# GpSimd makes the low weight halves of the late expert units, and VectorE's one-hot rows move ahead in its queue

## The chip, the cores and the metric

One core of one Trainium2 chip. The metric is device time in microseconds (us); the kernel before takes 1877.83 us, the median of three runs (1876.46 to 1878.59).

## The reference

Two transformer blocks over 256 tokens of width 1024, in float32. The stage that matters is the expert layer of the first block. Each token has eight heads, each head picks 16 of 128x128 experts, and an expert is a row of `u_tab` and a row of `v_tab`:

```python
def expert_chunk(args):
    hx, ix, gx = args
    u = u_tab[ix]
    act = jax.nn.gelu(jnp.einsum('chkd,cd->chk', u, hx).astype(jnp.float32))
    vv = v_tab[ix]
    return jnp.einsum('chk,chkd->cd', (gx * act).astype(vv.dtype), vv)
```

## The kernel before

The weights come as a stream of units, each 128 partitions x 2048 float32 (1 MB), through a ring of four slots that SyncE's queue loads. A float32 product is made of three passes of a faster type: ScalarE rounds a unit into its high half (`split_hi`, line 304), an engine subtracts it from the unit, which gives the low half (`split_lo`, VectorE, line 310; `gpsimd`, line 1834, for some units), and TensorE multiplies high by high, high by low and low by high (`unit_T_split`, line 347). A unit has two blocks, each with 16 matmuls of the high half and then 8 of the low half, so TensorE can begin a unit with the high half alone and waits at the 17th matmul for the low one (`k.lo_ready`).

The expert layer doesn't gather rows: it computes all 16384 experts densely, and multiplies by a gate matrix G that is zero for the experts not chosen. There are 64 up-units (F to F+63, F being the first) and then 64 down-units. The first 20 up-units (`EARLY_R`) are done while VectorE still searches for the top 16. The 44 late ones, 20 to 63, are interleaved by `up_turns` with 64 groups of four tokens: turns 0 to 64, with a late unit j at about two turns of every three (unit 40 at turn 30, 41 at 31, 42 at 33, 43 at 34, and so on). Each engine works through its own queue in the order in which it is written:

- TensorE, at turn g: the unit of the turn (it needs its high and low half, and that unit j-2 has been joined), then `spread` of group g (line 1677), which needs VectorE's one-hot rows of group g.
- ScalarE, at a turn with unit j: `gelu(j-1)` (line 1776), `split_hi` of unit j+1, and at every turn `copy(g-1)` (line 1783), which waits for VectorE's `multiply(g-1)`.
- VectorE, at a turn with unit j: `combine(j-1)` (lines 1983 and 1985), which joins the activations of the last unit with G, then `split_lo` of unit j+1, then at every turn `multiply(g-1)` (line 1972), then `heat(g+1)` (lines 1958 and 1961), which makes the one-hot rows of group g+1 and may begin once TensorE has spread group g-1.
- GpSimd makes low halves in the query projection and for up-units 0 to 11 (`POOL_R`), and has nothing to do in the late units.

`heat` is four `tensor_scalar` instructions, whose input and output lie in SBUF, and one `tensor_tensor` with two inputs in SBUF. `combine` and `multiply` read PSUM and at most one tensor in SBUF. GpSimd's low half is a `tensor_tensor` with two inputs in SBUF.

Of the kernel before, what the change touches and what calls it, by code (L numbers as in the profile page):

```python
# [177 lines left out]
def carve(k, at, *dims):  # L178

    n = int(np.prod(dims))  # L180
    assert at + n <= k.ARENA, (at, n)
    v = k.arena[:, at:at + n]
    if len(dims) == 1:
        return v
    names = "abcd"[:len(dims)]
    return v.rearrange(f"p ({' '.join(names)}) -> p {' '.join(names)}",
                       **{x: d for x, d in zip(names[1:], dims[1:])})


class Layout:  # L190
# [5 lines left out]
    def take(self, *dims):  # L196
        v = carve(self.k, self.at, *dims)
        self.at += int(np.prod(dims))
        return v
# [93 lines left out]
def plain(ap):  # L293

    return ap.bitcast(F32)
# [11 lines left out]
def split_lo(k, dve, u, turn=0):  # L307

    dve.wait_ge(k.hi_ready, turn + (u - k.whole_units + 1))
    dve.tensor_tensor(k.ring_lo[:, u % RING, :], k.ring[:, u % RING, :], plain(k.w_hi[:, u % 2, :]), ALU.subtract).then_inc(k.lo_ready, 1)  # L310
# [339 lines left out]
def over(ap, n):  # L650

    return ap.rearrange("p (a s) -> p a s", a=1).to_broadcast([P, n, ap.shape[1]])
# [885 lines left out]
PAIRS = 64  # L1538
EARLY_R, GROUP_T = 20, 4
GROUPS = S // GROUP_T  # L1540
POOL_R = 12
# [4 lines left out]
def up_turns():  # L1546


    n = PAIRS - EARLY_R
    return {round(i * GROUPS / (n - 1)): EARLY_R + i for i in range(n)}  # L1550
# [13 lines left out]
def peer(k, begin, seam):  # L1564
# [3 lines left out]
    F, Q = U["peer"], U["peer_q"]  # L1568
# [36 lines left out]
    def split_unit(j):  # L1605


        return F + j

    up_at = up_turns()  # L1610
# [216 lines left out]
                seam.squares(act, dh, tt)  # L1827

    def gpsimd(pool):
        for u in range(Q + 2, F + POOL_R):  # L1830
            n = u - k.whole_units
            pool.wait_ge(k.hi_ready, n + 1)
            pool.wait_ge(k.lo_ready, n)
            pool.tensor_tensor(k.ring_lo[:, u % RING, :], k.ring[:, u % RING, :], plain(k.w_hi[:, u % 2, :]),  # L1834
                               ALU.subtract).then_inc(k.lo_ready, 1)

    def vector(dve):
# [113 lines left out]
        def heat(g):  # L1951


            if g >= 2:
                dve.wait_ge(spread_mm, g - 1)
            for n in range(GROUP_T):
                i1, gate = (slotsT[:, c, g * GROUP_T + n:g * GROUP_T + n + 1] for c in (0, 2))
                dve.tensor_scalar(hot[:, g % 2, 0, n, :], k.iota, i1, gate, ALU.is_equal, ALU.mult)  # L1958
            i2 = slotsT[:, 1, g * GROUP_T:(g + 1) * GROUP_T].rearrange("p (t n) -> p t n", n=1)\
                .to_broadcast([P, GROUP_T, KEYS])  # L1960
            dve.tensor_tensor(hot[:, g % 2, 1, :, :], over(k.iota, GROUP_T), i2, ALU.is_equal)\
               .then_inc(hot_ready, 1)

        def multiply(g):


            dve.wait_ge(spread_mm, g + 1)
            if present(g) > EARLY_R:
                dve.wait_ge(combined, present(g) - EARLY_R)
            c = 2 * present(g)  # L1970
            at = slots_of(k.G, g * GROUP_T)[:, 0:c, :]
            dve.tensor_tensor(at, at, bank[g][:, :].rearrange("p (t n) -> p n t", t=GROUP_T)[:, 0:c, :],  # L1972
                              ALU.mult).then_inc(multiplied, 1)

        def combine(j, g):


            t = g * GROUP_T
            dve.wait_ge(gelu_out, j + 1)
            act, at = halves(ps[j % 2][:, :]), k.G[:, 2 * j:2 * j + 2, :]  # L1980
            if t:
                dve.wait_ge(spread_out, g)
                last = dve.tensor_tensor(at[:, :, 0:t], at[:, :, 0:t], act[:, :, 0:t], ALU.mult)
            if t < S:
                last = dve.tensor_copy(at[:, :, t:], act[:, :, t:])
            last.then_inc(combined, 1)
# [2 lines left out]
        dve.wait_ge(k.unit_done, F)  # L1989
        heat(0)  # L1990
        for g in range(GROUPS + 1):
            if g in up_at and up_at[g] > EARLY_R:
                combine(up_at[g] - 1, max(g - 1, 0))
                split_lo(k, dve, split_unit(up_at[g] + 1))
            if g >= 1:
                multiply(g - 1)
            if g + 1 < GROUPS:
                heat(g + 1)
        take = lambda d, at: dve.tensor_tensor(weighted_lo[:, d % 2], k.G[:, at, :], plain(weighted_hi[:, d % 2]),  # L1999
                                               ALU.subtract).then_inc(weighted_ready, 1)  # L2000
        dve.wait_ge(weighted_round, 1)
# [3 lines left out]
        def body(d, i):  # L2005
            if d == PAIRS - 1:
                return
            dve.wait_ge(weighted_round, i * 4 + (d + 2))
            take(d + 1, bass.ds(i * 8 + 2 * (d + 1), 2))
            split_lo(k, dve, split_unit(PAIRS + d + 1), turn=i * 4)  # L2010

        downs(dve, body)
        dve.wait_ge(k.x_here, 16)
        dve.wait_ge(k.g_here, 16)
        for dh in range(2):
            for tt in range(TT):
# [3 lines left out]
                else:  # L2020
# [5 lines left out]
                   .then_inc(seam.weighed, 1)  # L2026

    return Stage(sync=sync, tensor=tensor, scalar=scalar, vector=vector, gpsimd=gpsimd)


# [1780 lines left out]
```

## Time and profile before

| what | value |
|---|---|
| median of three runs | 1877.83 us |
| span of the profiled execution | 1874.2 us |
| TensorE busy | 97% of the span |
| VectorE busy | 70% |
| ScalarE busy | 49% |
| GpSimd busy | 6% |
| the stretch of the late units | about 480 to 783 us |

The time of an engine is the time its instructions took; TensorE's matmuls are pipelined, so its busy share says that it had work, not that it ran at its peak. The profiled execution's span is 3.6 us under the median of the runs. Read first which engine never waits in a stretch, then by how much the others' results are ready ahead of it.

### The profile page before, as it was taken

The numbers are of one execution on the slowest core, as the hardware profiler recorded it, in microseconds if no ns is written. First come the engines' busy times: TensorE is split into PE (matmuls) and PEld (weight loads), VectorE is DVE, ScalarE is ACT, GpSimd is POOL, SyncE is SP. The second block draws the span as 40 slices with busy tenths as digits, with TensorE's granted clock in tenths as the row PEclk, the third lists the DMA queues.
The fourth block names the chain that finished last, engine by engine and source line by source line (L and its number), as shares of the span: only waits on it lengthen the run. The fifth ranks groups of instructions, "written<-read, shape, count | busy, mean of one in ns | idle before, by whom it ended". The sixth has DMA issues, their size and how long they took to land.

```text
span 1874.2 us, 30697 instructions
## 1 busy us (share of the span) xinstructions
PE 1824.1 (97%) x12639; PEld 1677.6 (90%) x12639; DVE 1305.0 (70%) x2098; ACT 922.9 (49%) x1238; POOL 116.3 (6%) x75
## 2 busy tenths in 40 slices
PE   7999899999999999999999999999999999989998
PEld 7999899999999999988888888888888889878887
DVE  5567875999788888755555557887577445757744
ACT  6447635444344343444444445766455343546533
POOL 0000002670000000000000000030000000100000
PEclk9999999999999999999999999997999999989999
DMA  6444345454444443465555553421155456625543
GB/s 236 162 159 161 132 180 204 168 188 170 153 155 147 146 158 137 160 232 193 189 200 186 195 197 124 148 83 64 65 183 179 178 200 221 175 96 206 186 169 145
DMA packets 44757, 310.66 MB, mean 166 GB/s; under 512 B 5182, under 2 KB 5694, under 8 KB 8160
## 3 DMA queue, kind: packets, MB, share of 16 engines
q1 hardware_dynamic: 42592, 303.58, 44.9%
q0 software_dynamic: 1472, 4.86, 1.4%
q8 instruction: 86, 1.41, 0.3%
q10 hardware_dynamic: 576, 0.55, 0.1%
q14 instruction: 31, 0.25, 0.0%
HBM read 306.84 MB, written 2.13 MB: 165 GB/s over the span
## 4 chain that ended last, share of the span: by engine, by line
PE 69%; DVE 12%; ACT 2%; issue 1%; POOL 0%; ACTq 0%; DVEq 0%
PE bank L347 20%; PE bank L1706 18%; PE bank L3034 9%; PE bank L358 6%; PE bank L362 3%; PE bank L1677 3%; PE bank L3293 2%; DVE s_arena L1846 1%; DVE s_ring_lo L310 1%; PE bank L446 1%; PE bank L2659 1%; DVE s_arena L1843 1%; DVE s_arena L1889 1%; DVE s_arena L2121 1%; PE bank L2597 1%
## 5 line engine op out<-in xcount | busy, mean ns | idle before, releaser
L310 DVE TENSOR_TENSOR s_ring_lo<-s_ring,s_w_hi 128x2048 fp32r<-128x2048 f32 x227 | 519.7, 2290 | 173.1 <-ACT s_w_hi L304 168.6
L304 ACT ACTIVATE s_w_hi<-s_ring 128x2048 fp32r<-128x2048 f32 x244 | 465.8, 1909 | 132.1 <-PE bank L347 42.3
L347 PE MATMUL bank<-s_h_r,s_w_hi 128*128 128x256 f32 x3072 | 405.2, 285 | 0.3 <-DVE s_arena L3522 0.3
L347 PEld LDWEIGHTS bank<-s_h_r,s_w_hi 128*128 128x128 f32 x3072 | 381.7, 192 | 4.8 <-issue 3.6
L1706 PE MATMUL bank<-s_w_hi,s_h_r 128*128 128x512 f32 x1008 | 238.8, 389 | 0.3 <-issue 0.3
L1706 PEld LDWEIGHTS bank<-s_w_hi,s_h_r 128*128 128x128 f32 x1008 | 189.2, 188 | 39.6 <-issue 0.4
L347 PE MATMUL bank<-s_h_r,s_ring_lo 128*128 128x256 f32 x1536 | 215.7, 283 | 1.4 <-DVE s_ring_lo L310 1.4
L347 PEld LDWEIGHTS bank<-s_h_r,s_ring_lo 128*128 128x128 f32 x1536 | 198.1, 192 | 1.8 <-DVE s_ring_lo L310 1.8
L1806 ACT ACTIVATE s_h_r<-s_arena 128x512 fp32r (+1 forms) x64 | 40.4, 632 | 184.6 <-PE bank L1706 184.6
L3006 DVE TENSOR_TENSOR s_ring_lo<-s_ring,s_spare_r 128x2048 fp32r<-128x2048 f32 x32 | 73.1, 2291 | 78.6 <-ACT s_spare_r L2992 78.6
L1706 PE MATMUL bank<-s_ring_lo,s_h_r 128*128 128x512 f32 x504 | 124.5, 389 | 0.0
L358 PE MATMUL bank<-s_h_r,s_w_hi 128*128 128x512 f32 x480 | 120.4, 393 | 0.0
L3034 PE MATMUL bank<-s_spare_r,s_mid_r 128*128 128x512 f32 x512 | 119.8, 390 | 0.0
L3034 PEld LDWEIGHTS bank<-s_spare_r,s_mid_r 128*128 128x128 f32 x512 | 95.7, 188 | 20.6 <-ACT s_spare_r L2992 0.5
L1706 PEld LDWEIGHTS bank<-s_ring_lo,s_h_r 128*128 128x128 f32 x504 | 94.6, 188 | 19.6
L1999 DVE TENSOR_TENSOR s_h_r<-s_arena,s_h_r 128x512 fp32r<-128x512 f32 x64 | 44.3, 692 | 90.8 <-ACT s_h_r L1806 90.8
L1783 ACT ACTIVATE s_arena<-bank 128x344 f32<-128x344 f32 (+31 forms) x64 | 20.5, 321 | 173.7 <-DVE s_arena L1972 173.7
L2992 ACT ACTIVATE s_spare_r<-s_ring 128x2048 fp32r<-128x2048 f32 x32 | 61.1, 1915 | 88.8 <-DMA s_ring<-weights 88.8
L1834 POOL TENSOR_TENSOR s_ring_lo<-s_ring,s_w_hi 128x2048 fp32r<-128x2048 f32 x18 | 83.3, 4630 | 335.8 <-ACT s_w_hi L304 335.8
L358 PEld LDWEIGHTS bank<-s_h_r,s_w_hi 128*128 128x128 f32 x480 | 86.3, 189 | 15.6
L1958 DVE TENSOR_SCALAR s_hT<-s_consts,s_slots 128x128 f32<-128x128 f32 x256 | 71.1, 342 | 0.0
L362 PEld LDWEIGHTS bank<-s_h_r,s_ring_lo 128*128 128x128 f32 x480 | 65.3, 190 | 5.8 <-DVE s_ring_lo L310 1.3
(464 smaller groups left out, 2501.3 us busy)
## 6 DMA issues: line engine op xcount, KB each, us to landing
s_ring<-weights SPq DMA_DIRECT2D x282, 1024.0 KB, 4.8
s_arena<-bias_by_distance POOLq DMA_DIRECT2D x12, 384.0 KB, 7.9
s_arena<-mem SPq DMA_DIRECT2D x1, 1024.0 KB, 5.7
s_x<-x SPq DMA_DIRECT2D x1, 1024.0 KB, 13.4
x_away<-s_x SPq DMA_DIRECT2D x1, 1024.0 KB, 7.9
s_arena<-sub_keys SPq DMA_DIRECT2D x1, 1024.0 KB, 11.0
s_arena<-x_away SPq DMA_DIRECT2D x1, 1024.0 KB, 8.4
out<-s_x SPq DMA_DIRECT2D x2, 512.0 KB, 2.6
```

The source lines that it names most:

```text
L304: act.activation(k.w_hi[:, u % 2, :], k.ring[:, u % RING, :], ACT.Copy).then_inc(k.hi_ready, 1)
L310: dve.tensor_tensor(k.ring_lo[:, u % RING, :], k.ring[:, u % RING, :], plain(k.w_hi[:, u % 2, :]), ALU.subtract).then_inc(k.lo_ready, 1)
L347: last = pe.matmul(out[:, nb * S:(nb + 1) * S], w[:, c, nb * P:(nb + 1) * P], h[:, c, :], start=(n == 0 and c == 0), stop=(n == 2 and c == 7))
L358: pe.matmul(banks[nb][:, :], hi[:, c, nb * P:(nb + 1) * P], h_both[:, :, c, :], start=(c == 0), stop=False)
L362: last = pe.matmul(banks[nb][:, 0:S], lo[:, c, nb * P:(nb + 1) * P], h_hi[:, c, :], start=False, stop=(c == 7))
L1677: last = pe.matmul(bank[g][:, n * KEYS:(n + 1) * KEYS], hot[:, g % 2, 0, n, :], hot[:, g % 2, 1, n, :], start=True, stop=True)
L1706: last = pe.matmul(ps[4 + 2 * tt + dh][:, :], g[:, b, tt * P:(tt + 1) * P], w[:, b, dh * 512:(dh + 1) * 512], start=(d == 0 and n == 0 and ...
L1834: pool.tensor_tensor(k.ring_lo[:, u % RING, :], k.ring[:, u % RING, :], plain(k.w_hi[:, u % 2, :]), ALU.subtract).then_inc(k.lo_ready, 1)
L1958: dve.tensor_scalar(hot[:, g % 2, 0, n, :], k.iota, i1, gate, ALU.is_equal, ALU.mult)
L2992: act.activation(wide_hi[:, u % RING], slot(k, u), ACT.Copy).then_inc(k.hi_ready, 1)
L3006: dve.tensor_tensor(lo, w, plain(wide_hi[:, u % RING]), ALU.subtract).then_inc(k.lo_ready, 1)
L3034: last = pe.matmul(ps[4 + 2 * pair + tt][:, :], m[:, 8 * q + c, tt * P:(tt + 1) * P], w[:, c, at, :], start=(q == 0 and n == 0 and c == 0) ...
```

## The change

There are three edits. GpSimd's list of low halves gets the units F+22 to F+64 (43 units: the late up-units from 22 on, and the first down-unit); VectorE's `split_lo` of these units is taken out. At each turn VectorE's `heat(g+1)` comes first, ahead of `combine` and `multiply`. In the down loop VectorE waits for GpSimd's last low half before its first own one.

```diff
     def gpsimd(pool):
-        for u in range(Q + 2, F + POOL_R):
+        for u in (*range(Q + 2, F + POOL_R), *range(F + EARLY_R + 2, F + PAIRS + 1)):
             n = u - k.whole_units
             pool.wait_ge(k.hi_ready, n + 1)
             pool.wait_ge(k.lo_ready, n)
@@
         heat(0)
         for g in range(GROUPS + 1):
+            if g + 1 < GROUPS:
+                heat(g + 1)
             if g in up_at and up_at[g] > EARLY_R:
                 combine(up_at[g] - 1, max(g - 1, 0))
-                split_lo(k, dve, split_unit(up_at[g] + 1))
             if g >= 1:
                 multiply(g - 1)
-            if g + 1 < GROUPS:
-                heat(g + 1)
@@
             take(d + 1, bass.ds(i * 8 + 2 * (d + 1), 2))
+            if d == 0:
+                dve.wait_ge(k.lo_ready, F + PAIRS + 1 - k.whole_units)
             split_lo(k, dve, split_unit(PAIRS + d + 1), turn=i * 4)
```

## Rows read from the trace of the kernel before

**Rows 1.** The page's busy times: us, share of span, instructions (in the page's first lines).
```profile
PE 1824.1 (97%) x12639; PEld 1677.6 (90%) x12639; DVE 1305.0 (70%) x2098; ACT 922.9 (49%) x1238; POOL 116.3 (6%) x75
```
**Rows 2.** Busy times by stretch, late units: length, engines, granted clock, DMA share, GB/s.
```profile
482.00:782.00 300.00, 300.00 (x2540) 300.00 (x2539) 254.49 (x501) 119.52 (x149) 0.00 (x0) 1.00 0.41 149
```
**Rows 3.** Chain that ended last, one lap of the late units: start, us, engine, line.
```profile
642.99 5.75 PE bank L347 x48
648.75 0.89 PE bank L1677 x8
...
657.18 5.75 PE bank L347 x48
```
**Rows 4.** TensorE's one wait from 478 to 791 us: us in total, times, longest.
```profile
PE bank L1706 <- issue: 0.3, 1, 0.3
```
**Rows 5.** Timeline inside that stretch: start, us, what, idle before it and its releaser.
```profile
634.60 0.58 ACT L1776 ACTIVATE bank<-bank 128x512 f32<-128x512 f32 x1 [0.40 <-PE bank L347]
635.09 1.91 ACT L304 ACTIVATE s_w_hi<-s_ring 128x2048 fp32r<-128x2048 f32 x1
...
635.40 0.42 DVE L1983 TENSOR_TENSOR s_arena<-s_arena,bank 128x264 f32<-128x264 f32 x1
635.74 0.41 DVE L1985 COPY s_arena<-bank 128x248 f32<-128x248 f32 x1
637.03 2.29 DVE L310 TENSOR_TENSOR s_ring_lo<-s_ring,s_w_hi 128x2048 fp32r<-128x2048 f32 x1 [0.88 <-ACT s_w_hi L304]
...
639.24 0.51 DVE L1972 TENSOR_TENSOR s_arena<-s_arena,bank 128x344 f32<-128x344 f32 x1
...
639.78 0.31 ACT L1783 ACTIVATE s_arena<-bank 128x168 f32<-128x168 f32 x1 [2.78 <-DVE s_arena L1972]
...
644.74 1.12 PE L347 MATMUL bank<-s_h_r,s_ring_lo 128*128 128x256 f32 x8
```
**Rows 6.** The page's row of heat's tensor_scalar; then two heats in the timeline.
```profile
L1958 DVE TENSOR_SCALAR s_hT<-s_consts,s_slots 128x128 f32<-128x128 f32 x256 | 71.1, 342 | 0.0
...
476.48 1.11 DVE L1958 TENSOR_SCALAR s_hT<-s_consts,s_slots 128x128 f32<-128x128 f32 x4
...
478.11 1.11 DVE L1958 TENSOR_SCALAR s_hT<-s_consts,s_slots 128x128 f32<-128x128 f32 x4
```
**Rows 7.** Timeline: GpSimd's low halves, then VectorE's instructions that met them.
```profile
409.09 4.63 POOL L1834 TENSOR_TENSOR s_ring_lo<-s_ring,s_w_hi 128x2048 fp32r<-128x2048 f32 x1 [1.12 <-ACT s_w_hi L304]
414.86 4.77 POOL L1834 TENSOR_TENSOR s_ring_lo<-s_ring,s_w_hi 128x2048 fp32r<-128x2048 f32 x1 [1.14 <-ACT s_w_hi L304]
...
411.23 2.77 DVE L1896 TENSOR_TENSOR s_arena<-s_arena 128x256 f32<-128x256 f32 x1
...
414.73 0.42 DVE L1900 CAST s_arena<-s_arena 128x512 f32<-128x512 uint32 x1
415.18 4.60 DVE L1903 CAST s_arena<-s_arena 128x256 f32<-128x256 uint32 x1
```
**Rows 8.** Timeline: a GpSimd memset, and VectorE beside it.
```profile
1148.20 2.67 POOL L2150 MEMSET s_arena<- 128x3072 f32 x1
...
1149.28 0.42 DVE L2283 TENSOR_TENSOR s_spare_r<-s_arena,s_spare_r 128x256 fp32r<-128x256 f32 x1
...
1149.77 1.13 DVE L2287 TENSOR_SCALAR s_arena<-s_consts 128x31 f32<-128x31 f32 x1
```
**Rows 9.** A GpSimd low half; a VectorE line (ns min/median/max) of the same moments.
```profile
315.09 4.63 POOL L1834 TENSOR_TENSOR s_ring_lo<-s_ring,s_w_hi 128x2048 fp32r<-128x2048 f32 x1 [0.30 <-ACT s_w_hi L304]
...
L1873 DVE SCALAR_TENSOR_TENSOR s_arena<-bank,s_cols,s_slots x8: 475/477/484, 316.1 to 318.8; 128x256 f32<-128x256 f32 x8
```
**Rows 10.** VectorE instructions of other sizes with no GpSimd beside them: ns min/median/max.
```profile
L1911 DVE TENSOR_TENSOR s_arena<-s_arena x1: 424/424/424, 421.4 to 421.4; 128x256 f32<-128x256 f32 x1
```
**Rows 11.** Busy times by stretch, later stages with TensorE less busy (columns as above).
```profile
1130.00:1140.00 10.00, 6.12 (x28) 5.47 (x26) 7.67 (x17) 5.68 (x19) 0.96 (x1) 0.70 0.43 151
...
1250.00:1260.00 10.00, 8.70 (x58) 7.96 (x57) 7.21 (x21) 6.29 (x14) 6.05 (x13) 1.00 0.01 2
```

## The prediction

> **What bounds the kernel now.** I read the busy times of the page first: TensorE has work in 97% of the span, GpSimd in 6% [rows 1]. That says nothing of one stage, so next come the busy times of the late units alone: in 300 us from 482 us on TensorE is busy for all 300, at the full granted clock of 2.4 GHz, VectorE for 254, ScalarE for 120, GpSimd for none [rows 2]. The chain that ended last is TensorE's own here. It runs in laps of three turns: two units of 5.75 us with spreads of 0.89 us between them, and from one unit's start to the second next unit's start 657.18 - 642.99 = 14.19 us pass [rows 3]. The waits of the stretch leave TensorE 0.3 us of idleness, at its end [rows 4]. Last, the timeline says how far ahead VectorE is: the low half that it makes from 637.03 to 639.32 is first read by matmuls at 644.74 [rows 5], so it lies ready 5.4 us early.
>
> So TensorE sets the pace, VectorE has 45 us to spare, and taking work off VectorE can by itself give back no more than the 0.3 us of TensorE's wait. The question is only whether the new arrangement keeps up with 14.19 us a lap.
>
> **The change part by part.** The profiled span of 1874.2 us is 3.6 us under the median of 1877.8; I add what the laps lose to the median.
>
> VectorE loses 43 subtractions of 2.29 us [rows 5], 98 us of work that hid under TensorE: worth nothing.
>
> GpSimd gains 43 subtractions. One takes 4.63 us [rows 7], so 9.26 us in a lap of 14.19. By throughput alone that fits. Latency too: after a unit ends, ScalarE's gelu and rounding take 0.49 + 1.91 = 2.4 us [rows 5] and GpSimd 4.63, about 7.1 us with two handovers, where the second next unit wants its low half about 5.75 + 2.6 (three spreads) + 2 (its first 16 matmuls) = 10.3 us after that end.
>
> But GpSimd and VectorE don't run side by side in all things. In the early stage, where they meet, a VectorE `tensor_tensor` with both inputs in SBUF began at 411.23 and took 2.77 us, ending at 414.00; GpSimd's subtraction ended at 413.72 [rows 7], and the same size with no GpSimd beside it takes 0.42 us [rows 10]. It had waited until 413.58, that is for all of GpSimd's instruction but its last 0.14 us. A single-input cast from SBUF to SBUF took 4.60 us from 415.18, until GpSimd was done at 419.63 [rows 7]. A `tensor_scalar` of only 31 elements took 1.13 us and ended at 1150.90, with GpSimd's memset, which ended at 1150.87; the two-input subtraction just before, beside the same memset, took its usual 0.42 us [rows 8]. What reads PSUM and one tensor in SBUF isn't touched: eight such instructions between 316.1 and 318.8, beside GpSimd's subtraction from 315.09, took 475 to 484 ns, evenly [rows 9]. So `heat`, four `tensor_scalar` and one `tensor_tensor` with two inputs, can't start while GpSimd subtracts; `combine` and `multiply` can.
>
> The Trainium skill (SBUF — State Buffer, Who interferes with whom) says the same as a lock on a shared pair of ports, held for a whole instruction by whichever of the two was first. By that rule, as by the rows, `heat` and the subtraction exclude each other.
>
> Price of `heat`: 478.11 - 476.48 = 1.63 us [rows 6], three in a lap, 4.89 us. With GpSimd's 9.26 us that is 14.15 of 14.19 us for one shared resource. It would only just fit if one of the two were always ready to go in, and it isn't, since GpSimd's next high half hangs on ScalarE, and ScalarE on VectorE. I follow the queues around turn 31 (units 41 and 42 at turns 31 and 33). VectorE: heat(32), combine(40), multiply(30); heat(33), multiply(31); heat(34), combine(41). ScalarE: copy(30), copy(31), gelu(41), rounding of 43. Once the cushion of 5.4 us is used up, this ring closes:
> - GpSimd's low half of 41: 4.49 us (4.63 less 0.14)
> - heat(32), which had waited for it: 1.63
> - GpSimd's low half of 42, whose high half is long there: 4.49; combine(40) and multiply(30) run beside it
> - heat(33), behind it: 1.63
> - multiply(31) 0.51, copy(31) 0.31, gelu(41) 0.49, rounding of 43 1.91 [rows 5]: 3.22
> - four handovers by semaphore. The subtraction starts 637.03 - (635.09 + 1.91) = 0.03 us after the rounding [rows 5], the copy 0.03 us after the multiply; I take 0.08 each, 0.3 in all
> and then GpSimd begins the low half of 43. Sum 15.8 us for two units, against 14.19: 1.6 us a lap. TensorE, idle for that time, is 90% busy. The move of `heat` to the front matters here: it puts multiply, copy and gelu behind a blocked instruction. Of 22 laps the first one and a half live on the cushion; 20.5 x 1.6 = 33 us. Forecast 1877.8 + 33 = 1911 us.
>
> Bounds of unknown costs. If multiply and copy find room beside GpSimd, the ring is 0.82 shorter: 16 us, 1894. If each handover of the shared resource costs up to 0.3 us (GpSimd's back-to-back start has 0.30 us before it [rows 9]) twice a lap, it is 12 us more, 1923. The new wait ahead of the first own low half in the down loop costs nothing: GpSimd's last low half belongs to the first down-unit, which TensorE needs earlier than the one that VectorE makes behind the wait. What it costs if GpSimd is late is one subtraction, 4.6 us, inside the same bounds. No DMA is moved; slots come free later only as TensorE is later.
>
> **The rivals.**
> *GpSimd gets in between.* Four of VectorE's `tensor_scalar` take 1.11 us where one takes 0.34, so each starts 0.26 us after the last, before that has ended [rows 6]; my forecast has VectorE keep the shared resource through a whole `heat`. If instead a waiting GpSimd takes it after any single instruction, the low half of 42 starts right behind that of 41 (a gap of about 0.3 us), heat(32) waits for both, and combine(40) and multiply(30) are no longer hidden. The ring: 4.63 + 0.3 + 4.49 + 1.4 (the rest of a heat) + 0.75 (a combine: 635.74 + 0.41 - 635.40 [rows 5]) + 0.51 + 1.63 + 3.22 + 0.4 = 17.3 us, 3.1 us a lap, 20.5 x 3.1 = 64 us: 1942 us. Nothing in the trace decides: GpSimd got in at 414.86 + 0.14, behind a cast that ended at 415.15 and ahead of one that came at 415.18 [rows 7], but there VectorE had a pause.
> By the Trainium skill's sentence on the same page, "Issue order, not op shape, decides who blocks", taken instruction by instruction, this rival would be the forecast.
>
> *No exclusion for these shapes.* If `heat` could run beside the subtraction, a longer ring would still pace the stage a little: heat 1.63, multiply, copy, gelu and rounding 3.2, low half 4.63, the 32 matmuls that follow it 3.8, a spread 0.89, handovers 0.4, 14.6 us: 0.4 x 20.5 = 9 us, 1887 us. Rows 7 and 8 speak against it.
>
> *Not slower.* GpSimd's 9.26 us and the heats' 4.89 us of every lap fall into turns that fit: each heat in one of GpSimd's pauses, none late. Then the low half comes about 10.3 - 7.1 = 3 us early, TensorE never waits, and the time is 1877.8, at best 0.3 us less. It decides if the two pauses of a lap, together 4.93 us, take whole heats; with heats of 1.63 us three don't divide into two equal pauses of 2.46 us, which speaks against it.
>
> *Clock.* If TensorE's waits bring its granted clock down for a while, the time goes above 1950. In this profile 10 us with TensorE 61% busy had a mean granted clock of 0.70, in part at the 1.2 GHz level, but 10 us at 87% kept 1.00, the 2.4 GHz level [rows 11]; the forecast's laps are at 90%, the first rival's at 82%.
>
> **How the numbers follow.** Forecast (VectorE keeps the resource through a heat, 1894 to 1923) 50%; GpSimd in between (about 1935 to 1949) 33%; no exclusion (1880 to 1889) 7%; not slower 4% and some unseen gain 1% (it would have to lie outside this stage); clock or more 5%. Predicted is the likeliest case, 1911 us. The range takes both of the first two cases with a margin for the price of handovers, 1890 to 1950; 17% lie outside. About 0.2% (3.8 us) is what a measurement of this kernel can tell from no change: faster 0.01, same 0.04, slower 0.95.
>
> **What the profile after would show.** In the stretch of the late units: POOL 43 subtractions, about 4.6 us each; VectorE's `tensor_scalar` or `tensor_tensor` of heat with single instructions of 2 to 4.6 us, ending just after a GpSimd end; the starts of every second unit 15.8 us apart (17.3 for the rival, 14.6 without exclusion); TensorE waiting at its low-half matmuls for POOL's line and at the spreads for line 1961, together about 33 us; a VectorE that looks busier although it does less, since a blocked instruction counts as busy. If two GpSimd subtractions run back to back with a heat cut in two, the first rival holds. All else in the span should be as long as before. I am wrong if heat's `tensor_scalar` keep their 0.34 us beside GpSimd, or if GpSimd's own grow instead.

## The result, and the profile after

| | before | after |
|---|---|---|
| median of the runs | 1877.1 us | 1920.3 us |
| range of the runs | 1874.8 to 1878.6 | 1918.8 to 1922.0 |
| span of the profiled execution | 1874.2 us | 1917.0 us |
| ratio, 95% interval | | 1.0229 (1.0214 to 1.0243) |

The kernel is 43 us slower. The kernel before has a fourth run here, so its median is 1877.1 us where three runs gave 1877.83. The prediction said 1911 us, in a range of 1890 to 1950. The first lines of the page after answer to [rows 1]:

```profile
span 1917.0 us, 30741 instructions
...
PE 1834.7 (96%) x12639; PEld 1680.2 (88%) x12639; DVE 1345.1 (70%) x2055; ACT 922.1 (48%) x1238; POOL 315.6 (16%) x118
```

VectorE has 43 instructions less, 98 us of work, and yet is busy 40 us longer. The page's row of heat's `tensor_scalar` says where: it answers to the first of [rows 6], where 256 of them took 71.1 us.

```profile
L1958 DVE TENSOR_SCALAR s_hT<-s_consts,s_slots 128x128 f32<-128x128 f32 x256 | 205.5, 864 | 38.7 <-PE bank L1677 38.7
```

That is 134 us more for the same instructions: time in which they stood blocked, which the trace counts as busy. TensorE's matmuls of the first down-unit mark the end of the late units. The timeline has them here before and after (one line of each kernel):

```profile
783.34 0.93 PE L1706 MATMUL bank<-s_w_hi,s_h_r 128*128 128x512 f32 x3 [0.27 <-issue]
```
```profile
827.53 0.63 PE L1706 MATMUL bank<-s_w_hi,s_h_r 128*128 128x512 f32 x2
```

44.2 us later, of which the rest of the span gives 1.4 back. So the whole loss lies in the late units, up to the start of the down-units. Their busy times (as [rows 2]) and TensorE's waits there (as [rows 4]):

```profile
482.00:782.00 300.00, 271.09 (x2217) 264.01 (x2216) 259.98 (x403) 103.52 (x127) 170.64 (x37) 1.00 0.37 131
```
```profile
PE bank L347 <- POOL s_ring_lo L1834: 18.5, 20, 1.1
PE bank L1677 <- DVE s_hT L1961: 15.1, 20, 0.8
```

TensorE, busy for all 300 us before, has 29 us of gaps, at a granted clock that stays at its full level (2.4 GHz). It waits in turn for GpSimd's low halves and for VectorE's one-hot rows, 33.6 us in 40 waits, up to the end of the late units. The other 10.6 of the 44.2 us don't show as idle time. A matmul of this product is recorded 0.28 us long though the next one starts 0.12 us after it (eight take 1.12 us, sixteen 2.08), so at least 0.16 us of each wait counts as busy, and the eight behind a low-half wait take 1.22 us. One lap in the timeline shows how the two block each other (GpSimd, VectorE and ScalarE of the kernel after):

```profile
654.17 9.39 POOL L1834 TENSOR_TENSOR s_ring_lo<-s_ring,s_w_hi 128x2048 fp32r<-128x2048 f32 x2 [6.98 <-ACT s_w_hi L304]
...
656.03 7.86 DVE L1958 TENSOR_SCALAR s_hT<-s_consts,s_slots 128x128 f32<-128x128 f32 x4 [1.70 <-PE bank L1677]
...
663.82 0.68 DVE L1961 TENSOR_TENSOR s_hT<-s_consts,s_slots 128x512 f32<-128x512 f32 x1
664.42 0.42 DVE L1983 TENSOR_TENSOR s_arena<-s_arena,bank 128x264 f32<-128x264 f32 x1
...
665.69 1.11 DVE L1958 TENSOR_SCALAR s_hT<-s_consts,s_slots 128x128 f32<-128x128 f32 x4
...
667.32 0.50 DVE L1972 TENSOR_TENSOR s_arena<-s_arena,bank 128x344 f32<-128x344 f32 x1
...
667.86 0.31 ACT L1783 ACTIVATE s_arena<-bank 128x168 f32<-128x168 f32 x1 [1.74 <-DVE s_arena L1972]
668.07 0.59 ACT L1776 ACTIVATE bank<-bank 128x512 f32<-128x512 f32 x1
...
668.58 1.90 ACT L304 ACTIVATE s_w_hi<-s_ring 128x2048 fp32r<-128x2048 f32 x1
...
670.56 9.40 POOL L1834 TENSOR_TENSOR s_ring_lo<-s_ring,s_w_hi 128x2048 fp32r<-128x2048 f32 x2 [7.01 <-ACT s_w_hi L304]
```

GpSimd makes two low halves back to back, a heat that began at 656.03 ends only at 664.5, and after it combine, multiply, the next heat, multiply, copy, gelu and rounding follow one another until GpSimd may start again. 670.56 - 654.17 = 16.39 us a lap, against 14.19 [rows 3]: 2.2 us x 20 laps = 44 us. Narrower windows of the same timeline show how the first heat is cut:

```profile
656.03 2.80 DVE L1958 TENSOR_SCALAR s_hT<-s_consts,s_slots 128x128 f32<-128x128 f32 x1 [1.70 <-PE bank L1677]
...
658.89 4.66 POOL L1834 TENSOR_TENSOR s_ring_lo<-s_ring,s_w_hi 128x2048 fp32r<-128x2048 f32 x1
...
659.01 4.88 DVE L1958 TENSOR_SCALAR s_hT<-s_consts,s_slots 128x128 f32<-128x128 f32 x2
```

The first `tensor_scalar` waited until GpSimd's first subtraction, which ended at 658.75, was all but done. The second ran from 658.75 to 659.08. GpSimd's second subtraction, which stands from 658.89 on, came next, ahead of the third `tensor_scalar`, which stands from 659.01 and waited for all of it.

### The profile page after: what moved, and what is told of

It reads as the page before. It is cut to its first block, busy times and chain, and to the rows that moved or that the text cites. A ratio compares the mean times of both kernels' runs of the same rounds, so it can differ in the third digit from the quotient of the medians.

```text
span 1917.0 us, 30741 instructions
## 1 busy us (share of the span) xinstructions
PE 1834.7 (96%) x12639; PEld 1680.2 (88%) x12639; DVE 1345.1 (70%) x2055; ACT 922.1 (48%) x1238; POOL 315.6 (16%) x118
## 4 chain that ended last, share of the span: by engine, by line
PE 61%; DVE 17%; issue 4%; ACT 2%; POOL 0%; DVEq 0%; ACTq 0%
PE bank L1706 18%; PE bank L347 13%; PE bank L3035 9%; PE bank L358 6%; DVE s_hT L1958 5%; PE bank L362 3%; PE bank L1677 2%; PE bank L3294 1%; DVE s_arena L1846 1%; DVE s_ring_lo L310 1%; PE bank L446 1%; PE bank L2660 1%; DVE s_arena L1843 1%; DVE s_arena L1889 1%; DVE s_arena L2122 1%
## 5 line engine op out<-in xcount | busy, mean ns | idle before, releaser
L310 DVE TENSOR_TENSOR s_ring_lo<-s_ring,s_w_hi 128x2048 fp32r<-128x2048 f32 x184 | 421.0, 2289 | 145.2 <-ACT s_w_hi L304 140.7
L1834 POOL TENSOR_TENSOR s_ring_lo<-s_ring,s_w_hi 128x2048 fp32r<-128x2048 f32 x61 | 282.8, 4637 | 545.3 <-ACT s_w_hi L304 541.9
L1958 DVE TENSOR_SCALAR s_hT<-s_consts,s_slots 128x128 f32<-128x128 f32 x256 | 205.5, 864 | 38.7 <-PE bank L1677 38.7
L347 PEld LDWEIGHTS bank<-s_h_r,s_ring_lo 128*128 128x128 f32 x1536 | 197.6, 192 | 24.6 <-POOL s_ring_lo L1834 22.8
L1677 PE MATMUL bank<-s_hT 128*128 128x128 f32 x512 | 69.6, 279 | 15.2 <-DVE s_hT L1961 15.1
```

The source lines that it names most:

```text
L347: last = pe.matmul(out[:, nb * S:(nb + 1) * S], w[:, c, nb * P:(nb + 1) * P], h[:, c, :], start=(n == 0 and c == 0), stop=(n == 2 and c == 7))
L1677: last = pe.matmul(bank[g][:, n * KEYS:(n + 1) * KEYS], hot[:, g % 2, 0, n, :], hot[:, g % 2, 1, n, :], start=True, stop=True)
```

## The experiments

The theory after the result: a VectorE instruction that needs the resource shared with GpSimd waits for a whole GpSimd instruction; GpSimd gets in between the instructions of a heat; and the lap is a ring through blocked and ordinary instructions. The rivals: the shared resource is simply full (14.15 us of work for a lap of 14.19, as the prediction reckoned), so only its load counts; or one of the two edits does it alone. All ratios are to the kernel before, measured beside each run.

**One edit at a time.** `order_only` is the kernel before with this:

```diff
         for g in range(GROUPS + 1):
+            if g + 1 < GROUPS:
+                heat(g + 1)
             if g in up_at and up_at[g] > EARLY_R:
                 combine(up_at[g] - 1, max(g - 1, 0))
                 split_lo(k, dve, split_unit(up_at[g] + 1))
             if g >= 1:
                 multiply(g - 1)
-            if g + 1 < GROUPS:
-                heat(g + 1)
```

> The kernel before with only heat moved to the front of the turn; VectorE still makes the low halves. Both theories: TensorE is busy for the whole stretch with VectorE's low halves some us ahead, so nothing changes: 1877 us, within 2 us. If the order alone cost time, it would show here, up to 5 us: a low half made 1.6 us later a turn is still 3 us early.

Measured: 1878.5 us, ratio 1.0010 (1.0001 to 1.0020), and TensorE is busy for all 300 us of the stretch, as before. What little is lost lies behind it: in the profile the first down-unit starts at 785.32, 2.0 us later than before. The order alone costs 0.2% at most.

`old_order` is the opposite, the changed kernel with heat last again:

```diff
         for g in range(GROUPS + 1):
-            if g + 1 < GROUPS:
-                heat(g + 1)
             if g in up_at and up_at[g] > EARLY_R:
                 combine(up_at[g] - 1, max(g - 1, 0))
             if g >= 1:
                 multiply(g - 1)
+            if g + 1 < GROUPS:
+                heat(g + 1)
```

> GpSimd makes the late low halves as in the changed kernel, but VectorE's heat stays last in each turn. Theory (a ring through blocked instructions sets the lap): multiply, copy, gelu and rounding are no longer behind a heat in the same turn, so the lap falls from 16.4 us to about 15.4 and the time lies some 27 us above before, 1904 (1895 to 1912). Rival (the shared resource is simply full, 9.3 + 4.9 us and its handovers): order does not matter, 1920 us. Second rival (the new order is meant to help and does): slower than the changed kernel, above 1925.

Measured: 1905.2 us, ratio 1.0148 (1.0131 to 1.0165). GpSimd's low halves alone cost 28 us; the new order, harmless by itself, costs another 15 us on top of them. The busy times of the stretch for this kernel:

```profile
482.00:782.00 300.00, 278.53 (x2315) 274.73 (x2313) 295.69 (x424) 108.46 (x133) 178.27 (x39) 1.00 0.38 135
```

VectorE is busy or blocked for 296 of 300 us, with the fewest free moments of all versions, and TensorE has 21 us of gaps.

**Is it a ring, or is the resource full?** `round_first` takes something out of the ring that uses no shared resource:

```diff
                 if j > EARLY_R:
-                    gelu(j - 1)
                     split_hi(k, act, split_unit(j + 1))
+                    gelu(j - 1)
```

> The changed kernel, with ScalarE rounding unit j+1 ahead of the gelu of unit j-1. Theory (ring): the 0.5 us of gelu leaves the ring that paces each lap, 20 laps x 0.5 = 10 us less, 1910 us (1907 to 1913), laps of 15.9 us. Rival (the shared resource is full by throughput): no change, 1920 us.

Measured: 1911.8 us, ratio 1.0184 (1.0167 to 1.0201). The 8.5 us came out of a step of ScalarE, though GpSimd and VectorE put the same load on what they share. So the resource isn't full; latency in a ring sets the pace. `old_round_first` has the same edit with the old order:

> GpSimd makes the late low halves, heat last in each turn as before, and ScalarE rounds ahead of the gelu. Theory (ring): the gelu leaves this ring too, some 9 us under the same without it (1905), 1896 us (1893 to 1901). Rival (with the old order VectorE, busy or blocked all the time, is the bound, and ScalarE has no part in it): 1905 us.

Measured: 1896.7 us, ratio 1.0111 (1.0094 to 1.0128), 8.5 us under `old_order` by the medians, 7 by the ratios. The rounding and the gelu are in that ring too, although VectorE's queue looked full.

**What is it that waits?** `odd_rows` and `uneven_rows` change the shape of heat's `tensor_scalar`; both also set the columns that are no longer written to zero, once, ahead of the first heat. Neither computes the reference's result: `odd_rows` leaves key 127 of the first index out, `uneven_rows` writes wrong one-hot rows, and only their times are used. First:

```diff
-                dve.tensor_scalar(hot[:, g % 2, 0, n, :], k.iota, i1, gate, ALU.is_equal, ALU.mult)
+                dve.tensor_scalar(hot[:, g % 2, 0, n, 0:127], k.iota[:, 0:127], i1, gate, ALU.is_equal, ALU.mult)
```

> The changed kernel, with heat's four tensor_scalar writing 127 of 128 columns (the last is set to zero once, so key 127 of the first index is left out of the result). By the Trainium skill (VectorE: DVE Perf Modes, the perf-mode tier table and Mode 2x_2P) a single-input float32 instruction uses both ports only where the outermost sizes of input and output are both even or equal. Equal odd sizes may keep it. If the form with an odd size uses one port, no tensor_scalar waits (all under 0.5 us), only the two-input tensor_tensor does, and the time falls to about 1885 (1880 to 1895). If it still holds both, nothing changes: waits of up to 4.6 us on tensor_scalar, 1920 us. If every SBUF to SBUF instruction of VectorE is excluded, whatever its ports, also 1920 us, but with tensor_scalar some 0.07 us longer each where no GpSimd runs.

Measured: 1920.2 us, ratio 1.0229 (1.0212 to 1.0246), no change, and the instructions keep their median and their longest wait (the trace's row of the line: ns min/median/max):

```profile
L1958 DVE TENSOR_SCALAR s_hT<-s_consts,s_slots x256: 330/340/4769, 477.1 to 816.0; 128x127 f32<-128x127 f32 x128
```

So equal odd sizes keep whatever form the instruction had, its 340 ns and its waits. Then with sizes that differ:

```diff
-                dve.tensor_scalar(hot[:, g % 2, 0, n, :], k.iota, i1, gate, ALU.is_equal, ALU.mult)
+                dve.tensor_scalar(hot[:, g % 2, 0, n, 0:126].rearrange("p (a b) -> p a b", a=3)[:, :, 0:41],
+                                  k.iota[:, 0:123].rearrange("p (a b) -> p a b", a=3), i1, gate, ALU.is_equal, ALU.mult)
```

> The changed kernel, with heat's tensor_scalar written to three runs of 41 columns from 123 columns in one run (the rest is set to zero once, so the gate rows are not the reference's and the result is left wrong in the experts). The shapes of input and output differ now. If only the two-port form is excluded, these instructions last 0.06 us longer, none waits for GpSimd, and the time falls to about 1885 us (1880 to 1895), with only the two-input tensor_tensor waiting. If any tensor_scalar in SBUF waits for GpSimd, single waits of up to 4.6 us stay and the time is 1920 us or more.

Measured: 1889.5 us, ratio 1.0068 (1.0051 to 1.0085). The same row, and GpSimd's subtractions in this kernel:

```profile
L1958 DVE TENSOR_SCALAR s_hT<-s_consts,s_slots x256: 391/395/405, 477.7 to 783.8; 128x123 f32<-128x123 f32 x128
```
```profile
L1834 POOL TENSOR_TENSOR s_ring_lo<-s_ring,s_w_hi 128x2048 fp32r<-128x2048 f32 x43 | 204.0, 4745 | 174.0 <-ACT s_w_hi L304 170.7 <-POOL s_ring_lo L1834 0.5
```

Each instruction is 55 ns longer, and not one waits: the longest is 405 ns, where it was 4.6 us in the kernel after. 30 of the 43 us are gone. So it is the faster form of heat's `tensor_scalar` that excludes GpSimd. The edit changes the stride of the output along with its sizes, and no run parts the two.

```profile
640.05 9.62 POOL L1834 TENSOR_TENSOR s_ring_lo<-s_ring,s_w_hi 128x2048 fp32r<-128x2048 f32 x2 [5.15 <-ACT s_w_hi L304]
...
643.76 1.46 DVE L1962 TENSOR_TENSOR s_hT<-s_consts,s_slots 128x512 f32<-128x512 f32 x1
...
654.84 9.62 POOL L1834 TENSOR_TENSOR s_ring_lo<-s_ring,s_w_hi 128x2048 fp32r<-128x2048 f32 x2 [5.17 <-ACT s_w_hi L304]
```

A lap takes 14.79 us here (654.84 - 640.05), near the 14.6 of the prediction's third case, in which heat doesn't wait; that accounts for most of the 13 to 14 us that stay. What still waits is the two-input `tensor_tensor`: 21 of heat's 64 take 0.9 to 3.9 us in place of 0.68. It goes both ways, as GpSimd's mean rises from 4640 to 4745 ns. The Trainium skill (VectorE: DVE Perf Modes, What auto-detection actually checks) has the condition for the form that handles two elements per cycle: outermost sizes of source and destination both even, or equal. The trace agrees, 127 against 127 in the fast form at 340 ns, three runs of 41 against 123 out of it at 395.

**Who gets in?** `two_pieces` cuts every late subtraction:

```diff
+            cuts = [slice(0, UNIT)] if u < F + POOL_R else [slice(0, UNIT // 2), slice(UNIT // 2, UNIT)]
+            for at in cuts:
+                last = pool.tensor_tensor(k.ring_lo[:, u % RING, at], k.ring[:, u % RING, at],
+                                          plain(k.w_hi[:, u % 2, at]), ALU.subtract)
+            last.then_inc(k.lo_ready, 1)
```

> The changed kernel, with GpSimd's late low halves as two instructions of 1024 columns each. Theory (the shared resource is held for one instruction and goes to the other engine between two): no instruction of a heat waits over 2.5 us, GpSimd has twice as many places where VectorE gets in, and the lap falls by about 0.9 us: 1902 us (1895 to 1912). Rival (GpSimd holds on through its queue): single waits stay 4.6 us or more and the time stays 1920.

Measured: 1919.3 us, ratio 1.0225 (1.0208 to 1.0242). Half of the expectation held: no single wait is over 2.5 us (the 2.88 us below include the 0.69 of the instruction itself). The time, forecast at 1902, did not, and the timeline says why:

```profile
656.62 2.42 DVE L1961 TENSOR_SCALAR s_hT<-s_consts,s_slots 128x128 f32<-128x128 f32 x1
...
656.56 2.39 POOL L1836 TENSOR_TENSOR s_ring_lo<-s_ring,s_w_hi 128x1024 fp32r<-128x1024 f32 x1
...
659.21 2.43 DVE L1961 TENSOR_SCALAR s_hT<-s_consts,s_slots 128x128 f32<-128x128 f32 x1
...
659.09 2.46 POOL L1836 TENSOR_TENSOR s_ring_lo<-s_ring,s_w_hi 128x1024 fp32r<-128x1024 f32 x1
...
661.56 2.88 DVE L1964 TENSOR_TENSOR s_hT<-s_consts,s_slots 128x512 f32<-128x512 f32 x1
...
661.52 2.37 POOL L1836 TENSOR_TENSOR s_ring_lo<-s_ring,s_w_hi 128x1024 fp32r<-128x1024 f32 x1
```

At each border between two pieces one or two VectorE instructions get in, then the next piece. A heat has five, so its last, the `tensor_tensor` on which the spread hangs, still comes after the fourth piece.

`take_turns` is the experiment on the prediction's own arrangement. It makes GpSimd wait until VectorE's heat is whole, ahead of the second of two low halves (`turn_of` gives the turn of a unit):

```diff
             pool.wait_ge(k.lo_ready, n)
+            if turn_of.get(u - F - 1, 0) % 3 == 1:
+                pool.wait_ge(hot_ready, min(turn_of[u - F - 1] + 2, GROUPS))
```

> The changed kernel, with one wait more on GpSimd: ahead of the low half made for a turn directly behind another turn with a unit it waits until VectorE's next heat is whole. This forces the order that the prediction took for granted. Theory (only the order at the shared resource was misjudged): a lap of 15.7 us in place of 16.4, 20 laps, 14 us less, 1907 us (1903 to 1912). Rival (the size of the ring was misjudged and the order is of no weight): 1920 us, since the wait only adds to GpSimd's delay.

Measured: 1902.1 us, ratio 1.0127 (1.0110 to 1.0144): a wait more, and 18 us less, even a little under the band of the expectation (1903 to 1912). Its lap in the timeline:

```profile
645.61 4.58 POOL L1837 TENSOR_TENSOR s_ring_lo<-s_ring,s_w_hi 128x2048 fp32r<-128x2048 f32 x1 [4.61 <-ACT s_w_hi L304]
...
650.97 0.68 DVE L1964 TENSOR_TENSOR s_hT<-s_consts,s_slots 128x512 f32<-128x512 f32 x1
...
651.81 4.57 POOL L1837 TENSOR_TENSOR s_ring_lo<-s_ring,s_w_hi 128x2048 fp32r<-128x2048 f32 x1 [1.63 <-DVE s_hT L1964]
...
661.00 4.58 POOL L1837 TENSOR_TENSOR s_ring_lo<-s_ring,s_w_hi 128x2048 fp32r<-128x2048 f32 x1 [4.61 <-ACT s_w_hi L304]
```

661.00 - 645.61 = 15.39 us, 1.2 over TensorE's 14.19, where the expectation had 15.7. `turns_round_first` adds the edit of `round_first`:

> take_turns with ScalarE rounding ahead of the gelu. Theory (the predicted ring has the gelu in it): 0.5 us a lap less again, 10 us under take_turns, 1897 us. Rival (some other path is next): no change against take_turns.

Measured: 1892.0 us, ratio 1.0075 (1.0058 to 1.0092). The step of 10 us is as expected of this ring; the 1897 was built on the 1907 of `take_turns`.

**How much of GpSimd is too much?** `every_other` gives GpSimd every second late unit and VectorE the rest, behind GpSimd's:

```diff
-        for u in (*range(Q + 2, F + POOL_R), *range(F + EARLY_R + 2, F + PAIRS + 1)):
+        for u in (*range(Q + 2, F + POOL_R), *range(F + EARLY_R + 2, F + PAIRS + 1, 2)):
@@
                 combine(up_at[g] - 1, max(g - 1, 0))
+                if (up_at[g] + 1) % 2:
+                    dve.wait_ge(k.lo_ready, F + up_at[g] + 1 - k.whole_units)
+                    split_lo(k, dve, split_unit(up_at[g] + 1))
```

> The changed kernel, but GpSimd makes only every second late low half, VectorE the others, behind GpSimd's. Theory (the ring, with two subtractions of 4.6 us back to back ahead of a heat): only one can stand ahead now, so most of the loss goes: 1880 to 1892 us, laps at or near TensorE's 14.2 us. Rival (it is the added latency of GpSimd for any unit that stops TensorE): half the loss stays, about 1898 us.

Measured: 1890.8 us, ratio 1.0075 (1.0058 to 1.0092): a third of the loss for half of the work. In the profile the first down-unit starts 12.0 us later than before. 4.2 us of that are one wait of TensorE at its start; the rest lies in laps that go from 14.19 to 14.65 us and over after the first six of the stretch, almost without an idle gap of TensorE, since such short waits hide in its busy time. `every_third` has a step of 3 in both places:

> GpSimd makes every third late low half, VectorE the others behind GpSimd's. Theory (a heat blocked once in two laps is caught up by the low halves' head start): no loss, 1877 to 1880 us. Rival (each GpSimd subtraction costs its share, a third of 43 us): 1890 us.

Measured: 1881.7 us, ratio 1.0023 (1.0014 to 1.0033), above the expectation. The loss isn't in proportion (a third of 43 us would be 14), but it isn't nothing. In the profile the down-units start 5.0 us later. Every third lap takes 14.55 us in place of 14.19, so the head start of the low halves doesn't catch up a blocked heat, as the expectation had it, and 2.4 us (0.3 before) lie at the end of the stretch:

```profile
783.15 4.57 POOL L1834 TENSOR_TENSOR s_ring_lo<-s_ring,s_w_hi 128x2048 fp32r<-128x2048 f32 x1 [15.49 <-ACT s_w_hi L304]
783.69 4.57 DVE L2001 TENSOR_TENSOR s_h_r<-s_arena,s_h_r 128x512 fp32r<-128x512 f32 x1 [0.87 <-ACT s_h_r L1806]
...
788.37 5.50 PE L1706 MATMUL bank<-s_w_hi,s_h_r 128*128 128x512 f32 x16 [2.37 <-issue]
```

VectorE's first `take` of the down loop has two inputs in SBUF, stands blocked behind GpSimd's last low half, and TensorE waits for it.

No version with GpSimd's late low halves beats the kernel before. That fits [rows 2]: TensorE had no gap there to close.

## Why the prediction was right in sign and range, and where it missed

- *TensorE sets the pace and can gain nothing.* Right. `order_only` leaves it at 300 of 300 us, and every version with GpSimd's help is slower.
- *GpSimd's subtraction at 4.63 us.* Right: the 43 late ones have a mean of 4.64.
- *Heat and the subtraction exclude each other; combine and multiply don't wait.* Right, shown by the blocked instructions and, for the fast form, by `uneven_rows`. In `take_turns` 24 two-input instructions of combine and multiply begin while GpSimd subtracts, and the longest takes 0.69 us, as long as beside no GpSimd.
- *VectorE keeps the shared resource through a whole heat.* This is the step that failed. GpSimd gets in between two of heat's instructions, which was the first rival, given 33%; the forecast's arrangement had 50%. In `take_turns`, where the kernel enforces it, the lap is 15.39 us and the time 1902; left alone it is 16.39 and 1920.
- *The size of the rings.* Both were too long, by parts that can be read off. The forecast's ring of 15.8 measured 15.39, the rival's of 17.3 measured 16.39. In the latter the two subtractions take 9.24 us from 654.17 to the release (9.42 reckoned), the rest of the heat 1.01 (1.4), and all from the combine at 664.42 to the next subtraction 6.14 (6.51). The last parts are as long as reckoned, but the engines' instructions overlap by about as much as the handovers cost, so the 0.4 us for handovers fell away.
- *The number.* That 1920 lies in the forecast's own band (1894 to 1923), and not in the rival's (1935 to 1949) whose mechanism it has, is luck. The predicted 1911 is near because a wrong arrangement and too long a ring partly cancel: with its own ring at the measured size the forecast would have been 1902, with the rival's the rival would have been 1877 + 20 x 2.2 = 1921.
- *The third case's price.* 0.4 x 20.5 is 8 us, not 9: a slip that changes nothing in the argument.
- *The move of heat to the front matters.* Right, as the comparison of `old_order` with the changed kernel shows: 15 us.
- *The end of the stretch costs nothing.* True of the kernel after, but not of all versions: 2.4 us in `every_third`, 4.2 in `every_other`, by an instruction (`take`) that the prediction didn't list among those that GpSimd blocks.
- *Clock.* The granted clock stayed at 1.00 in the stretch with TensorE 90% busy.
- *What the profile would show.* 43 subtractions, waits of 2 to 4.6 us on heat's instructions, and a VectorE that looks busier with less to do: all there. TensorE's waits were forecast at about 33 us as the whole loss; the 33.6 that the profile shows are only the visible part of 44, so that agreement is chance. The lap was neither 15.8 nor 17.3, and two subtractions back to back with a heat cut in two were there, the sign that the prediction gave for its first rival.

## What to carry to other kernels

Before work goes from VectorE to GpSimd, list the VectorE instructions that will run beside it: in this kernel two-input ones in SBUF, and single-input ones in the fast form, waited for a whole GpSimd subtraction (up to 4.6 us), and their wait showed as busy time, not as idleness. A sum of loads that fits (14.15 in 14.19 us) says little; write the ring of queues out, and ask of each blocked instruction what stands behind it on its engine. Where TensorE has no gap in a stretch, taking work off another engine has nothing to win there; here all eleven versions that did it were slower.

## What the runs showed of the hardware that was not expected

- GpSimd, once in line, takes the shared resource between two VectorE instructions that start 0.26 us apart (658.75 and 659.01); VectorE, in line for GpSimd's whole instruction, gets one or two of its own in at the border before GpSimd's next. Cutting GpSimd's instruction in two (4.63 us into 2 x 2.4) shortened single waits, and left the time at 1919 us.
- A `tensor_scalar` of 123 columns whose output has another shape than its input takes 395 ns in place of 340 and never waited for GpSimd (256 of them, the longest 405 ns). In this kernel that was worth 30 us for 55 ns an instruction.
- A wait added on the blocking engine made the kernel 18 us faster (`take_turns`).
- TensorE can lose time without an idle gap in the profile: in `every_other` laps of 14.65 us, 0.46 over the kernel before, stand in a stretch where it counts as busy for 299.17 of 300 us.
